# All 72-token projections with features on partitions, weights as two 64-column tiles, and eleven more weight buffers

**Trace summary.** The page is one execution under the profiler, slowest core; times in us unless marked ns, Lnnn a source line. Parts: engine busy times, 40 slices in busy tenths (PEclk is TensorE's granted clock), DMA queues, the critical chain, the costliest instruction groups (busy, mean ns, idle before and its releaser), DMA issues.

```text
span 385.8 us, 8149 instructions; the slowest of 8 cores (382.1 to 385.8 us)
## 1 busy us (share of the span) xinstructions
PE 369.3 (96%) x3320; PEld 276.9 (72%) x3320; DVE 234.2 (61%) x435; ACT 194.0 (50%) x342; POOL 93.7 (24%) x118
## 2 busy tenths in 40 slices
PE   7999999999999989999999999998999999999993
PEld 3789998999965647688995647465964776776761
DVE  0569979755756372733480523553247999998954
ACT  1455779538594346023552131424038596876820
POOL 2000000008799999965000100240000000000000
PEclk9999999999999989999999999999999999999999
DMA  6992320486675636533199999994689999999950
GB/s 98 318 340 118 111 78 32 139 297 207 232 229 211 219 113 219 183 147 110 51 291 317 335 349 318 358 342 155 194 300 307 319 335 333 327 340 339 351 68 31
DMA packets 16581, 88.34 MB, mean 229 GB/s; under 512 B 4448, under 2 KB 4704, under 8 KB 6560
## 3 DMA queue, kind: packets, MB, share of 16 engines
q1 hardware_dynamic: 16544, 87.82, 69.7%
HBM read 86.57 MB, written 1.24 MB: 228 GB/s over the span
## 4 chain that ended last, share of the span: by engine, by line
PE 74%; DVE 11%; ACT 6%; DMA 3%; issue 3%; SPq 2%; DVEq 0%; ACTq 0%
PE bank L825 34%; PE bank L982 13%; PE bank L780 9%; PE bank L788 9%; PE bank L794 5%; DMA x<-xT 3%; DVE ring_lo L1833 3%; SPq L556 2%; ACT ff_hi L1515 1%; ACT keys_by_token L1604 1%; ACT a_in L1645 1%; ACT h L1533 1%; PE bank L1401 1%; ACT w_hi L1515 1%; DVE values L1877 1%
## 5 line engine op out<-in xcount | busy, mean ns | idle before, releaser
L1833 DVE TENSOR_TENSOR ring_lo<-ring,ff_hi 128x2048 fp32r<-128x2048 f32 x28 | 63.4, 2289 | 6.1 <-ACT ff_hi L1515 6.0
L1515 ACT ACTIVATE ff_hi<-ring 128x2048 fp32r<-128x2048 f32 x28 | 53.2, 1913 | 8.9 <-PE bank L825 8.9
L1515 ACT ACTIVATE w_hi<-ring 128x1024 fp32r<-128x1024 f32 x22 | 22.8, 1054 | 33.9 <-PE bank L825 27.7
L825 PE MATMUL bank<-x_hi,w_hi 128*128 128x260 f32 x128 | 37.2, 290 | 0.7 <-DVE x_lo L1842 0.7
L825 PE MATMUL bank<-x_hi,ring_lo 128*128 128x260 f32 x128 | 36.2, 283 | 0.0
L825 PE MATMUL bank<-x_lo,w_hi 128*128 128x260 f32 x128 | 36.1, 282 | 0.0
L663 POOL TENSOR_TENSOR conv_out<-conv_out,conv_tap 128x408 f32<-128x408 f32 x30 | 32.7, 1091 | 2.4
L1833 DVE TENSOR_TENSOR ring_lo<-ring,w_hi 128x1024 fp32r<-128x1024 f32 x19 | 26.6, 1416 | 9.7 <-ACT w_hi L1515 9.4
L780 PE MATMUL bank<-x_own,ring 128*128 128x96 f32 (+1 forms) x256 | 30.4, 276 | 0.0
L780 PEld LDWEIGHTS bank<-x_own,ring 128*128 128x128 f32 x256 | 29.5, 192 | 0.2
L659 POOL TENSOR_TENSOR conv_tap<-u,par 128x408 f32<-128x408 f32 x30 | 29.6, 988 | 0.0
(11 more groups left out here) (339 smaller groups left out, 817.1 us busy)
## 6 DMA issues: line engine op xcount, KB each, us to landing
ring<-w SPq DMA_DIRECT2D x75, 1024.0 KB, 8.2
x<-xT SPq DMA_DIRECT2D x4, 520.0 KB, 10.9
ring<-w SPq DMA_DIRECT2D x4, 256.0 KB, 9.6
mem<-memT SPq DMA_DIRECT2D x1, 1024.0 KB, 11.5
cache_k<-kT SPq DMA_DIRECT2D x1, 1024.0 KB, 16.3
cache_v<-v SPq DMA_DIRECT2D x1, 1024.0 KB, 17.3
consts<-cst SPq DMA_DIRECT2D x1, 412.0 KB, 11.4
g<-g SPq DMA_DIRECT2D x1, 288.0 KB
```

The costliest lines, as they stand in the source:

```text
L825: ins = T.matmul(out, lhsT=a, rhs=b, start=(start and i == 0), stop=(stop and i == 2))
L1515: A_(high, w, ACT.Copy).then_inc(S("w_hi"), 1)
L1833: TT(low, w, high.bitcast(f32), sub).then_inc(low_made(n)[0], 1)
```

**Starting point.**

| | before |
|---|---|
| median of the runs | 388.37 us (388.03 to 408.3) |
| the profiled execution, its own time | 387.62 us |
| its span on the slowest core | 385.8 us |
| spans of the 8 cores | 382.1 to 385.8 us |
| TensorE busy (matmuls) | 369.3 us, 96% |
| TensorE weight loads busy | 276.9 us, 72% |
| VectorE busy | 234.2 us, 61% |
| ScalarE busy | 194.0 us, 50% |
| GpSimd busy | 93.7 us, 24% |
| moved by DMA | 88.34 MB, mean 229 GB/s |

**Reference program.**

```python
glu, qkv, og, beta_raw, dec_raw, g_a, g_b = jnp.split(x @ p['w_in'], IN_OFFSETS, axis=-1)
# branch A: causal depthwise conv of GLU, LayerNorm, silu -> cv;  branch B: gated delta rule over 512 tokens -> o
br_a = cv @ p['w_conv_out']
br_b = o @ p['w_dn_out']
mixed = jax.nn.sigmoid(g_a) * br_a + jax.nn.sigmoid(g_b) * br_b
h = layer_norm(DEEPNORM_ALPHA * x + mixed @ p['w_o'], p['ln1_g'], p['ln1_b'])
xq = h @ p['w_xq']                                   # 4 heads of 256
xo = softmax(xq @ mem_k.T / 16) @ mem_v @ p['w_xo']  # 256 memory tokens, mem_k and mem_v from mem @ w_mem_kv
h = layer_norm(DEEPNORM_ALPHA * h + xo, p['ln2_g'], p['ln2_b'])
ff = jnp.square(jax.nn.relu(h @ p['w_ff1'])) @ p['w_ff2']     # 1024 -> 4096 -> 1024
y = layer_norm(DEEPNORM_ALPHA * h + ff, p['ln3_g'], p['ln3_b'])
```

**Patch.**

- The items ga, gb, branch_conv, branch_delta, wo, xq, ff1, ffr1 to ffr3 and ff2 have weights stationary and the 72 tokens moving, all in fp32: each 128-column block of weights is two tiles of 64 columns, one for each half of the output's partitions. The results have features on partitions, so the four turning stages, with their copies, are gone.
- The items that had 128 weight columns stationary use the same two tiles; q and og move only the columns that are used.
- The feed-forward isn't split any more. Its second product is summed over all quarters in two PSUM banks; the residual is added at the end by VectorE, and the last norm takes its sums over partitions by a matmul with ones.
- Eleven more buffers: two take the slots of q once, in the place of x; three join at ffr1, once the memory products are made, and six more after the attention. Some loads move: the memory tokens are loaded ahead of ga instead of glu, and the stores of the memory keys and values come between the weight loads.

```diff
+AFTER_MEMORY, AFTER_ATTENTION = 3, 6
+KEPT_KEYS, KEPT_VALUES = RING + MORE + AFTER_MEMORY + 4, RING + MORE + AFTER_MEMORY + 5
+JOINS |= {FIRST_SLOT["ffr1"] + _i: RING + MORE + _i for _i in range(AFTER_MEMORY + AFTER_ATTENTION)}
+ONCE = {FIRST_SLOT["q"] + _i: RING + len(JOINS) + _i for _i in range(2)}
 _queue = list(range(RING))
 BUFFER = []
 for _s in range(SLOTS):
-    BUFFER.append(JOINS[_s] if _s in JOINS else _queue.pop(0))
-    _queue.append(BUFFER[-1])
+    BUFFER.append(JOINS[_s] if _s in JOINS else ONCE[_s] if _s in ONCE else _queue.pop(0))
+    if _s not in ONCE:
...
-FF_SLOT0 = FIRST_SLOT["ffr1"]
-SPLIT_AT |= {("ff1", 0): [DENSE], ("ff1", 4): [DENSE + 1], ("ff1", 7): [DENSE + 2]}
-LEAD = 3
-FF_PARTS = 4
...
-PLAN += [upto("mv1") - 1, ("mixt", 0, 2), 1]
-PLAN += [upto("wo") + 1, ("wot", 0, 2)]
 PLAN += [upto("xq") - 6, ("lnst", 0, 1)]
-PLAN += [upto("xq") + 1, ("xqt", 0, 2), 2, ("sc", 0, GROUPS), ("pt", 0, 1), 1, ("pt", 1, GROUPS), ("av", 0, GROUPS), ("aot", 0, GROUPS)]
-PLAN += [upto("ff1") - 6, ("lnst", 1, 2), 8, ("turn", 0, 2)]
-PLAN += [upto("ffr1"), ("resid", 0, 1), ("ff2", 0, 1), ("hidt", 0, 2), ("ff2", 1, 2), 8, ("ff2", 2, 3), ("hidt", 2, 4), ("ff2", 3, 4), 8,
-         ("ff2", 4, 5), ("hidt", 4, 6), ("ff2", 5, 8), ("yst", 0, 2)]
-
-NO_BANK = ("kts", "bdU", "bdS", "cvr", "cvs", "cvz", "onz", "ff2", "hidt", "resid", "yst")
+PLAN += [upto("xq") + 3, ("sc", 0, GROUPS), ("pt", 0, 1), 1, ("pt", 1, GROUPS), ("av", 0, GROUPS), ("aot", 0, GROUPS)]
+PLAN += [upto("ff1") - 5, ("lnst", 1, 2)]
+PLAN += [upto("ffr1"), ("ff2", 0, 2), 8, ("ff2", 2, 4), 8, ("ff2", 4, 8), ("yst", 0, 1)]
...
-                      ("const", 5.25), ("ones", 2), ("par", 1), ("small", 2.5), ("qlast", 0.5), ("aident", 0.5)):
...
+    places += [("whi", 0), ("mem", 0), ("memhi", 0)] + [("x", 8 * i) for i in range(4)] + [("kf", 0), ("xinv", 0)] + [("x", 0), ("x", 8)]
...
-    ff_hi = [parts(f"ff_hi{i}", "x", [P, SLOT], 8 * i) for i in range(FF_PARTS)]
...
+    def wide_of(name, n=TOK):
         b = 2 * (ITEM[name] % 2)
-        return flat[:, 512 * b:512 * b + ROW]
+        return flat[:, 512 * b:512 * b + KB * P].rearrange("p (j t) -> p j t", t=P)[:, :, 0:n]
 
...
+    START_LOADS = (("first_loaded", 16), ("x_loaded0", 16), ("x_loaded1", 32), ("x_loaded2", 32), ("x_loaded3", 32), ("const_loaded", 48), ("par_loaded", 48))
+    AFTER_START = dict(zip(range(RING + MORE, RING + MORE + len(START_LOADS)), START_LOADS))
...
+    JOIN_WAITS |= {RING + MORE + i: (("slot_used", FIRST_SLOT["mv3"] + 1),) for i in range(AFTER_MEMORY)}
+    JOIN_WAITS |= {RING + MORE + AFTER_MEMORY + i: (("av", GROUPS),) for i in range(AFTER_ATTENTION)}
+    for _b in (KEPT_KEYS, KEPT_VALUES):
+        JOIN_WAITS[_b] += (("stored", 32),)
+    JOIN_WAITS |= {b: (("x_read", 2), ("x_lo", KB + 4)) for b in ONCE.values()}
...
+        def memory_stores():
+
+            store("mk", mk[:, :, 0:MEM_OWN], emptied("mk3"))
+            store("mv", mv[0:MEM_OWN, 0], emptied("mv3"), emptied("mv2"))
+
+        later("ga", memory_tokens)
+        late.setdefault(FIRST_SLOT["ffr1"] + AFTER_MEMORY, []).append(memory_stores)
...
-        def four_blocks(name, rhs, n, ready):
+        def four_blocks(name, rhs, a, n, ready):
 
             out = unit(name)[0]
             for j in range(4):
@@ -777,72 +733,48 @@
                 w = cols_slot(s)[:, :, (j % 2) * P:(j % 2 + 1) * P]
                 for kb in range(KB):
                     ready(kb)
-                    ins = T.matmul(out[:, j * P:j * P + n], lhsT=w[:, kb], rhs=rhs(kb), start=(kb == 0), stop=(kb == KB - 1))
+                    for c in range(2):
+                        ins = T.matmul(out[half_rows(c), j * P + a:j * P + n], lhsT=w[:, kb, half_rows(c)], rhs=rhs(kb)[:, a:n],
+                                       start=(kb == 0), stop=(kb == KB - 1))
                 if j % 2:
                     ins.then_inc(S("slot_used"), 1)
                 yield
 
-        def own_rows(out, stationary, kb, w, start, stop):
-
-            for b in range(2):
-                T.matmul(out[0][CHUNK * b:CHUNK * (b + 1), 0:PC], lhsT=stationary(kb, 0, OWN), rhs=w[:, PC * b:PC * (b + 1)],
-                         start=start, stop=stop)
-
-        def sample_rows(out, stationary, kb, w, start, stop):
-
-            for b in range(4):
-                ins = T.matmul(out[1][32 * b:32 * b + 32, 0:SC], lhsT=stationary(kb, OWN, PAD), rhs=w[:, SC * b:SC * (b + 1)],
-                               start=start, stop=stop)
+        def block(out, w, moving, j, start, stop):
+
+            n = moving.shape[1]
+            for c in range(2):
+                ins = T.matmul(out[j // 4][half_rows(c), (j % 4) * P:(j % 4) * P + n], lhsT=w[:, j * P + CHUNK * c:j * P + CHUNK * (c + 1)],
+                               rhs=moving, start=(start and j % 4 == 0), stop=(stop and j % 4 == 3))
             return ins
 
-        def row_item(name, stationary, kbs, ready):
+        def wide_item(name, moving, kbs, ready):
+
             out = unit(name)
-            last = len(kbs) - 1
-            for i in range(0, len(kbs), 2):
+            for i, kb in enumerate(kbs):
                 s = FIRST_SLOT[name] + i // 2
                 w_ready(s)
-                for k in (i, i + 1):
-                    ready(kbs[k])
-                    own_rows(out, stationary, kbs[k], rows_slot(s)[:, k % 2], k == 0, k == last)
-                yield
-                for k in (i, i + 1):
-                    ins = sample_rows(out, stationary, kbs[k], rows_slot(s)[:, k % 2], k == 0, k == last)
-                ins.then_inc(S("slot_used"), 1)
+                ready(kb)
...
-        def x_own(kb, a, b):
-            return xown[:, kb, P - PAD + a:P - PAD + b]
+        def x_own(kb):
+            return xown[:, kb, P - PAD:P - PAD + TOK]
 
         def from_t(buf):
-            return lambda kb, a, b: buf[:, kb, a:b]
+            return lambda kb: buf[:, kb]
...
-        def all_tokens(out, hi, lo, slot, kb, half, start, stop):
-
-            n = DENSE + slot - FF_SLOT0
-            pe.wait_ge(*low_made(n))
-            _, _, w_lo, w_hi = (a if isinstance(a, int) else a.rearrange("p (i c) -> p i c", c=D_MODEL)[:, kb % 2, HALVES[half]]
-                                for a in split_chunk(n))
-            return three_passes(out[half][0:PAD, 0:PC], hi[:, kb], lo[:, kb], w_hi, w_lo, start, stop)
-
-        def ff_rows(name):
-
-            out = unit(name)
-            for kb in range(KB):
-                pe.wait_ge(S("split_lo"), 1 + kb // 4)
-                for half in range(2):
-                    ins = all_tokens(out, h2_hi, h2_lo, FIRST_SLOT[name] + kb // 2, kb, half, kb == 0, kb == KB - 1)
-                if kb % 2:
-                    ins.then_inc(S("slot_used"), 1)
-                yield
...
-        def resid(i):
-
-            for what in PRODUCTS[-REC_BANKS:]:
-
-                for w in bank_read(*what):
-                    pe.wait_ge(*w)
-            pe.wait_ge(*prepared("scaled_ident"))
-            pe.wait_ge(S("h2_ready"), 2)
-
-            for kb in range(KB):
-                b, j = divmod(kb, 4)
-                T.matmul(ps[FF2_BANK + b][0:PAD, j * P:(j + 1) * P], lhsT=h2n[:, kb], rhs=aident[:], start=(j == 0), stop=False)
-
-        def hidt(i):
-
-            q, part = i // 2 + 1, i % 2
-            out = ps[REC_BANKS + part]
-            pe.wait_ge(S("hid_rows"), q)
-            if q > 1:
-
-                pe.wait_ge(*part_made(q - 1, part))
-            for j in range(4):
-                a = (4 * part + j) * P
-                ins = T.transpose(out[:, j * P:j * P + PAD], hid_rows[:, a:a + P], ident[0:PAD, 0:PAD])
-            ins.then_inc(S("hidt"), 1)
-
         def ff2(m):
 
+            if m == 0:
+                for what in PRODUCTS[-REC_BANKS:]:
+
+                    for w in bank_read(*what):
+                        pe.wait_ge(*w)
             q, part = m // 2, m % 2
-            pe.wait_ge(*part_made(q, part))
             out = ps[FF2_BANK], ps[FF2_BANK + 1]
-            blocks = range(4 * part, 4 * part + 4)
-
-            def rows(kb, half):
-                return all_tokens(out, hid_hi[q % 2], hid_lo[q % 2], FIRST_SLOT[f"ff2_{q}"] + kb // 2, kb, half, False,
-                                  q == QUARTERS - 1 and kb == KB - 1)
-
-            if m == 2 * QUARTERS - 1:
-
-                for half in range(2):
-                    for kb in blocks:
-                        ins = rows(kb, half)
-                    ins.then_inc(S("slot_used"), 1)
-                return
-            for kb in blocks:
-                for half in range(2):
-                    ins = rows(kb, half)
-                if kb % 2:
-                    ins.then_inc(S("slot_used"), 1)
+            pe.wait_ge(S("hidden_ready"), q + 1)
+            for i in range(2):
+                kbs = (4 * part + 2 * i, 4 * part + 2 * i + 1)
+                s = FIRST_SLOT[f"ff2_{q}"] + kbs[0] // 2
+                w_ready(s)
+
+                def add_block(j, kb):
```

(170 more changed lines are left out.)

222 lines of the change are left out of this document (56 added, 166 removed).

**Forecast.** TensorE was taken to bound before 193 us and the weight transfers after: 184 + 160 + 11 = 355 us of span, plus 2 us to time, 357 us, raised to 359 us for unforeseen waits; range 344 to 378 us.

**After the run.** The edit cost 1.2% of the run time.

| | before | after |
|---|---|---|
| median of the runs | 388.44 us | 393.92 us |
| ratio of the undisturbed runs | | 1.0116, 95% interval 1.0084 to 1.0148 |
| profiled execution, its own time | 387.62 us | 393.27 us |
| its span on the slowest core | 385.8 us | 391.5 us |
| TensorE matmul pairs in the trace | 3320 | 6072 |

What follows compares the result with a forecast made beforehand.

Steps and rivals of the forecast that it cites:

- The price of the new instruction: Projections of the 72 tokens: 256 instructions of 64 weight columns at 0.036 us each, 9.2 us per projection instead of 12.0 us.
- the way to the other side: Short instructions, thousands in a row, cost 0.055 us, 14 us per projection; time about 405 us; slower was given 0.07.
- After 193 us the transfers bound: From 193 us on, 55 MB at 345 GB/s take 160 us, plus 11 us for the last slot.
- the sum of 355 us of span: Whole kernel: 184 us, 160 us of transfers and 11 us behind them; 2 us between span and time give 357 us.
- The hole at 260 to 280 us: Only 155 and 194 GB/s flow there, as weight buffers admit no further load; the additional buffers fill it.
- Ahead of 193 us: TensorE bounds there: some 16 us less work, 9 us credited, since shorter fillers bare the waits of the recurrence.
- The term for the four early column items: Early column items, twice the work of xo, where 5 us are saved: they save about 11 us.
- A last norm some 3 us longer: End of the kernel: the final norm takes some 3 us longer than before.
- the splits and turns go: The turns of layout, and the splits on ScalarE and VectorE, go; no size given.

**Why the prediction was wrong.**

The prediction was 359 us, from 388 us, by shorter projections and transfers that run without a hole; measured were 393.9 us.

**The main cause.** The change nearly doubles TensorE's instructions, from 3,320 to 6,072 pairs of weight load and matmul, and while the weight transfers fill the DMA engines, its instructions can't be brought fast enough. In the feed-forward TensorE then stops after every 126 to 128 pairs; at the full clock a block takes 4.2 us, and with its stop 7.1 us on average, so a projection of 256 pairs takes 14.2 us, against 12.0 us before for the row items and 11 us for the split ones. With seven additional 1 MB loads that nothing waits for, behind the last weights, the stops appear in a stretch that had none: 543 pairs in 26.4 us instead of 544 in 18.9 us, and 10.9 us more in all (9.4 us on the core of these pairs, whose clock hardly differs). With a quarter of the bytes in the feed-forward slots and every instruction as it was, nearly all stops are gone and the span is 355.6 us instead of 391.5 us. With 128 weight columns per instruction, half as many instructions, there is no such stop at all, but a pair costs 0.112 us and the kernel takes 427.4 us. The fetch of instructions itself is not seen in the trace as something that TensorE waits for; that it is the cause follows from these three runs and from the equal counts. The granted clock, 0.956 instead of 0.994 on the slowest core, is not the cause: in the feed-forward, blocks at a partly lowered clock take 6.5 to 7.1 us with their stop, those at 2.4 GHz 6.8 to 7.6 us.

On the block, the Trainium skill ("Runtime: NRT & Kernel Launch", Instruction fetch mechanics) says that instructions are refilled in blocks of 16 KiB, 256 instructions, over a DMA queue of the engine's own. 126 to 128 pairs are 252 to 256 instructions, and the page after counts 48 instruction transfers for 0.79 MB (before: 27 for 0.44 MB), where TensorE's 12,144 weight loads and matmuls make 47.4 blocks of 256 (before: 6,640, or 25.9), so the trace agrees. That section calls the cost of crossing a block mostly hidden; here the measurement differs: in the feed-forward, with the DMA engines full, it was 0.6 to 3.5 us per block.

**Where the 5.7 us of span came from**, by the starts of the stages on the slowest core of each trace:

| stretch | before | after | difference |
|---|---|---|---|
| to the first matmul of branch_conv | 206.0 us | 202.1 us | -3.9 |
| from there to the first of ffr1 | 90.4 us | 94.3 us | +3.9 |
| ffr1 to the last matmul of the feed-forward | 82.7 us | 85.8 us | +3.1 |
| last norm and store | 6.7 us | 9.3 us | +2.6 |

These are two different cores. The medians of the eight cores differ by -5.1, +0.2, +4.8 and +2.6 us, 2.5 us in all: on the typical core the time is lost in the feed-forward and the last norm.

**Step by step.**

- The price of the new instruction, 0.036 us from a burst of 32 with 64 columns moving: right. 256 pairs with 72 columns take 8.1 to 8.4 us without a stop. What failed is that it was used for 1,800 pairs in a row under full transfers, where the pace is 14.2/256 = 0.055 us. The prediction named this very figure, 0.055 us for thousands in a row, as the way to the other side, but gave it 0.07 and knew no cause. That case came out at 405 us, for which it shows no sum; it charged the slow pace to all projections, while the last 544 pairs, after the transfers, ran at 0.032 us and gave back some 13 us.
- "After 193 us the transfers bound", with 11 us behind them: wrong, the step that the sum of 355 us of span rested on. The transfers ended near 361 us, not at 344 us, and then some 600 pairs were still to run, so that 30 us followed instead of 11 us. These 19 us more are the larger part of the 36 us missed, and they come from the supply of instructions: the 1,200 pairs ahead ran at the pace of the stops. Of the 17 us ahead, by the GB/s line, some 4 us are a later start, some 7 us a hole that remains, and some 6 us a rate of 324 instead of 345 GB/s behind it; these are estimates. A resource at 100% was taken for the limit, and what it does to others that share it was left out.
- The hole at 260 to 280 us, to be filled by more buffers: one at about 255 to 265 us remains (95 GB/s in one slice), and with the eight old buffers the kernel takes only some 3.3 us more. The buffers finish the transfers earlier, to an end that no longer decides.
- Ahead of 193 us, 16 us less work and 9 us of it credited: 3.9 us arrived at branch_conv, 5.1 us on the median core. The term for the four early column items, 11 us, was too large: it priced all of them at 72 columns moving, but the two of glu move 102, at 0.050 us per matmul, and the matmuls of the four are busy for 22.3 us instead of 30.5 us. And TensorE stops there too, 11.0 us in all between 60 and 202 us, where the DMA engines are full for some microseconds at a time. One of these stops, 1.5 us at 87.8 us, has hardly any transfers beside it (a share of 0.05), so the traffic is not shown to be behind every one. In the kernel before with only the column items changed, and their moving columns as they were, the early items are 4.8 us shorter and have 4.9 us of stops: only xo0 and xo1 gained, some 2.2 us.
- A last norm some 3 us longer: right, 2.6 us. It now has a sum over partitions by 16 matmul instructions (2.2 us) and a chain of row operations on VectorE.
- That the splits and turns go: right, VectorE lost 67 us of work and ScalarE 61 us. Neither had been what TensorE waited for: before, only 2.4 us of its waits were put down to a split. But a split projection had 48 wide instructions, 0.23 us each, where there are 256 pairs now; 48 in 11 us didn't run short of instructions.

**What to carry to other kernels.**

Count the instructions per microsecond, not only their time. When many small matmuls replace few wide ones while the DMA engines are full, compare the time of 128 pairs of weight load and matmul with the pace that the supply allows, here 7.1 us; below that, a shorter instruction gains nothing until the traffic ends. A mean share of the DMA engines doesn't show whether they are full: here they were 0.54 busy on average in the first 200 us, and 0.98 to 0.99 around a stop of 3.4 us. "Issue" gaps at equal counts of instructions are the sign, and more traffic that nobody waits for is the test.

**What the runs showed of the hardware.**

- With 336 GB/s of weight traffic TensorE got a block of 127 pairs each 7.06 us; with 5 GB/s, 544 pairs ran through at 0.032 to 0.035 us.
- The clock fell after the longer stops, and that was free. In the changed kernel, the stretch behind the stop of 3.2 us:

```profile
302.30:303.30 1.00, 1.00 (x21) 1.00 (x22) 0.00 (x0) 0.00 (x0) 0.00 (x0) 0.64 1.06 393
303.30:304.30 1.00, 1.00 (x22) 1.00 (x22) 0.00 (x0) 0.00 (x0) 0.00 (x0) 0.50 0.98 336
...
306.30:307.30 1.00, 1.00 (x40) 1.00 (x38) 0.00 (x0) 0.00 (x0) 0.00 (x0) 1.00 1.06 401
```

  A granted clock of 0.50 is the level of 1.2 GHz, 1.00 that of 2.4 GHz. The block at the low level took 5.80 us and the stop behind it 1.01 us, 6.8 us together; the one at full clock took 4.20 us and its stop 3.21 us, 7.4 us together. So the slow block took from its stop what it lost: the supply sets the pace, not the clock. Where no stop follows, the clock counts: with the seven additional loads, the last 193 pairs of the slowest core took 9.4 us at a granted clock of 0.63, 0.049 us each, against 0.032 us at 1.00.
- One instruction with 128 stationary columns and 72 moving costs 0.112 us, two with 64 columns in two halves of the output 0.064 us in all when they are supplied.
